# Rounding the first out-projection tile ahead of the last head's norm, with the last head's chunk at the end of the sums

## What was changed

ScalarE rounds the first weight tile (`out_high(0)`) ahead of the last head's square, not after its root. VectorE makes the low part of chunk 10 and of the first quarter of the tile ahead of the last head's mean, and the other three quarters between the mean and `head_out`. TensorE sums 15 chunks of one half, then 15 of the other, and then chunk 11 of both; it waits for chunk 11 ahead of the last six products of a pair of halves. The number of operations and their sizes stay.

```diff
--- before.py
+++ after.py
@@ -990,10 +990,10 @@
                         mix_high(c)
                 if h == 0:
                     act.activation(zF[:, Z_MO:Z_MO + 6], zF[:, Z_MO:Z_MO + 6], ACT.Sigmoid).then_inc(hn_gate, 1)
+            out_high(0)
             ml_square(HEADS - 1)
             mix_high(10)
             ml_root(HEADS - 1)
-            out_high(0)
             mix_high(11)
             out_high(1)
 
@@ -1193,8 +1193,8 @@
                 dve.wait_ge(mix_hi_made, MIX.index(c) + 1)
                 tt(mix_part[1][:, c], mix_raw[:, c], mix_part[0][:, c].bitcast(F32), ALU.subtract).then_inc(mix_lo_made, 1)
 
-            def out_low(t):
-                for q in range(4):
+            def out_low(t, quarters=range(4)):
+                for q in quarters:
                     dve.wait_ge(out_hi_made, 4 * t + q + 1)
                     cols = slice(1024 * q, 1024 * q + 1024)
                     tt(out_lo[(Y_OUT + t) % 2][:, cols], ring_flat[(Y_OUT + t) % 2][:, cols],
@@ -1568,10 +1568,11 @@
 
 
             modulation_late(3).then_inc(mod_made, 1)
+            mix_low(10)
+            out_low(0, range(1))
             ml_mean(HEADS - 1)
-            mix_low(10)
+            out_low(0, range(1, 4))
             head_out(11, m_rs)
-            out_low(0)
             mix_low(11)
             out_low(1)
 
@@ -2228,15 +2229,14 @@
                     hi, lo = (t[:, :].rearrange("p (c n) -> p c n", c=KC) for t in (out_hi[x], out_lo[y % 2]))
                     for m in range(2):
                         pe.wait_ge(prod_out, i * 4 + (2 * x + m + 3))
-                        for b in range(2):
+                        for b, c in [(b, c) for b in range(2) for c in MIX[:-1]] + [(b, MIX[-1]) for b in range(2)]:
                             out, cols = bank(2 * m + b, 0, (256, T - 256)[b]), slice(256 * b, (256, T)[b])
-                            for c in MIX:
-                                if c == 11:
-                                    pe.wait_ge(mix_lo_made, KC)
-                                wc = slice(P * m, P * m + P)
-                                mm(out, hi[:, c, wc], mix_part[0][:, c, cols], start=c == MIX[0], stop=False)
-                                mm(out, hi[:, c, wc], mix_part[1][:, c, cols], start=False, stop=False)
-                                ins = mm(out, lo[:, c, wc], mix_part[0][:, c, cols], start=False, stop=c == MIX[-1])
+                            wc = slice(P * m, P * m + P)
+                            if c == MIX[-1] and b == 0:
+                                pe.wait_ge(mix_lo_made, KC)
+                            mm(out, hi[:, c, wc], mix_part[0][:, c, cols], start=c == MIX[0], stop=False)
+                            mm(out, hi[:, c, wc], mix_part[1][:, c, cols], start=False, stop=False)
+                            ins = mm(out, lo[:, c, wc], mix_part[0][:, c, cols], start=False, stop=c == MIX[-1])
                         ins.then_inc(prod_made, 1)
 
             pe.wait_ge(sq_used, 2 * KC)
```

## The program it belongs to

```python
h = rms(h) * gain * sigmoid(o_pre)                 # _mlstm, per head
mix = concatenate([o_gla, o_ml, o_s5], -1) @ w_out # 2048 x 2048
x = x + g1[:, None] * mix
h = rms(x, norm_gain[1]) * (1 + sc2) + sh2
x = x + g2[:, None] * peer(h, wq, keys, u, v)      # 16384 experts, top 16 of 8 heads
```

## Where the time went without the edit

| | before |
|---|---|
| median of three runs | 4469.44 us (4465.87 to 4478.98) |
| time of the profiled execution | 4459.9 us |
| span of the profiled execution | 4458.2 us |
| TensorE (PE) busy | 4313.8 us, 97% |
| VectorE (DVE) busy | 2859.9 us, 64% |
| ScalarE (ACT) busy | 1276.9 us, 29% |
| GpSimd (POOL) busy | 959.8 us, 22% |
| PE's share of the chain that ended last | 92% |
| mean granted TensorE clock | 0.965 |

### One profiled run, no edit

One profiled execution on the slowest core, in us unless ns is written; L12 is line 12 of the kernel. 1 busy time (PEld: TensorE's weight loads), 2 busy tenths in 40 slices (PEclk: granted clock), 3 DMA queues, 4 the chain that ended last, 5 costly groups with the idle time before them and its releaser, 6 DMA issues.

```text
span 4458.2 us, 70608 instructions
## 1 busy us (share of the span) xinstructions
PE 4313.8 (97%) x29748; PEld 3989.2 (89%) x29748; DVE 2859.9 (64%) x3898; ACT 1276.9 (29%) x1431; POOL 959.8 (22%) x619
## 2 busy tenths in 40 slices
PE   6999999999989699999999999999999999999997
PEld 3777777776679699999999999999999999999997
DVE  2488212313453522888888588887787788888885
ACT  2000101211122112333444444443333333333332
POOL 1000000001100000000000222226777455545420
PEclk8999999997779899999999999999999999999998
DMA  9111211117752222566666588889999999989983
GB/s 385 45 57 57 81 50 62 57 57 256 281 209 101 73 76 85 184 207 203 202 206 206 196 318 326 320 308 374 389 379 391 328 334 327 334 323 330 331 320 146
DMA packets 248785, 993.99 MB, mean 223 GB/s; under 512 B 42921, under 2 KB 127337, under 8 KB 168729
## 3 DMA queue, kind: packets, MB, share of 16 engines
q1 hardware_dynamic: 152376, 652.83, 41.1%
q0 software_dynamic: 48320, 279.88, 16.4%
q10 hardware_dynamic: 47904, 58.74, 3.6%
HBM read 917.71 MB, written 73.64 MB: 222 GB/s over the span
## 4 chain that ended last, share of the span: by engine, by line
PE 92%; DMA 4%; DVE 3%; issue 1%; POOL 1%; ACT 0%; SPq 0%; DVEq 0%; ACTq 0%; POOLq 0%
PE PS L2258 13%; PE PS L2259 13%; PE PS L2260 13%; PE PS L2128 12%; PE PS L2347 6%; PE PS L2349 6%; PE PS L2348 6%; PE PS L2131 5%; PE PS L1892 2%; PE PS L2237 2%; PE PS L2239 2%; PE PS L2238 2%; PE PS L2321 1%; DMA arena<-in_w_ada 1%; PE PS L2212 1%; PE PS L2168 1%
## 5 line engine op out<-in xcount | busy, mean ns | idle before, releaser
L2258 PE MATMUL PS<-h_hi,blk_hi 128*128 128x256 f32 (+1 forms) x4608 | 1376.3, 299 | 41.7 <-DVE h_lo L1633 32.3
L2259 PE MATMUL PS<-h_lo,blk_hi 128*128 128x256 f32 (+1 forms) x4608 | 1366.5, 297 | 0.0
L2260 PE MATMUL PS<-h_hi,blk_lo 128*128 128x256 f32 (+1 forms) x4608 | 1366.2, 296 | 0.0
L2258 PEld LDWEIGHTS PS<-h_hi,blk_hi 128*128 128x128 f32 x4608 | 876.8, 190 | 44.9 <-issue 22.1
L2259 PEld LDWEIGHTS PS<-h_lo,blk_hi 128*128 128x128 f32 x4608 | 877.4, 190 | 0.0
L2260 PEld LDWEIGHTS PS<-h_hi,blk_lo 128*128 128x128 f32 x4608 | 876.7, 190 | 0.0
L1639 DVE TENSOR_TENSOR blk_lo<-arena,blk_hi 128x2048 fp32r<-128x2048 f32 x272 | 623.3, 2292 | 265.2 <-ACT blk_hi L1022 263.7
L744 POOL DMA_INDIRECT arena<-in_peer_v,attw x256 | 475.5, 1858 | 829.5 <-DVE arena L1755 750.9
L2347 PE MATMUL PS<-co_hi,ev_hi 128*128 128x320 f32 x2048 | 634.6, 310 | 7.1 <-DVE ev_lo L1789 6.6
L2348 PE MATMUL PS<-co_lo,ev_hi 128*128 128x320 f32 x2048 | 634.0, 310 | 0.0
L2349 PE MATMUL PS<-co_hi,ev_lo 128*128 128x320 f32 x2048 | 634.0, 310 | 0.0
(11 more groups left out here) (438 smaller groups left out, 4751.1 us busy)
## 6 DMA issues: line engine op xcount, KB each, us to landing
arena<-in_peer_ut SPq DMA_DIRECT2D x256, 1024.0 KB, 5.3
arena<-in_peer_v SPq DMA_DIRECT2D x256, 512.0 KB, 7.1
arena<-in_w_ada SPq DMA_DIRECT2D x48, 2048.0 KB, 9.3
arena<-in_w_f SPq DMA_DIRECT2D x17, 2048.0 KB, 8.2
activation_scratch<-arena ACTq DMA_DIRECT2D x128, 160.0 KB, 7.5
gate_scratch<-arena ACTq DMA_DIRECT2D x10, 2048.0 KB, 14.0
arena<-activation_scratch SPq DMA_DIRECT2D x32, 640.0 KB, 8.9
arena<-gate_scratch SPq DMA_DIRECT2D x32, 640.0 KB, 11.7
```

The lines of the kernel that those rows point to most:

```text
L2258: mm(out, hi[:, c], h_part[0][:, c, cols], start=c == 0, stop=False)
L2259: mm(out, hi[:, c], h_part[1][:, c, cols], start=False, stop=False)
L2260: ins = mm(out, lo[:, c], h_part[0][:, c, cols], start=False, stop=c == KC - 1)
```

## A guess before measuring

TensorE was taken as the limit, idle 11.8 us before the out-projection, then busy without a gap; starting about 7.3 us earlier should carry to the end, the clock giving or taking about 1 us: 4462 us, range 4454 to 4470.

## Measured

The kernel needs nearly the same time, 0.21% less.

The median fell from 4469.07 to 4460.23 us over 14 runs of each kernel (4456.96 to 4478.98 before, 4449.62 to 4465.48 after): ratio 0.9979, 95% interval 0.9970 to 0.9989, or 9.4 us less (4.9 to 13.4 by the interval). TensorE now waits 4.4 us ahead of the first out-projection product, where it waited 11.8 us.

The account below looks back on a forecast made before the run.

Parts of the forecast that it names:

- The size: At the first out-projection product: TensorE starts about 7.3 us earlier, near 1295.3 not 1302.66, giving 4462 us, 0.16% less.
- One quarter fits ahead of the mean: On VectorE before the last head's mean: chunk 10's low part and one 1.16 us quarter fit into 2.38 us idle.
- ScalarE's move delays nothing: On ScalarE ahead of the last square: rounding the first weight tile fits into 12.67 us of idle time.
- The feared case: At ScalarE's last square: late weights make square, mean and norm queue behind 3.9 us of rounding; time about 4473 us.
- The last head's chunk comes in time: In the out-projection: chunk's low part ends near 1302.1, wanted near 1308 after 90 products; about 6 us of slack.
- The clock: At the out-projection's start: TensorE's clock, 0.92 in the first 17 us and 1.00 later, takes or gives about 1 us.

## Looking back

### Why the prediction was right, and where it was off in detail

**The main cause.** The gain is the earlier start of the out-projection: TensorE's wait for the low part of the first weight tile fell from 11.8 to 4.4 us, because VectorE makes that part around the last head's mean and no longer behind the last head's whole norm. When that start was put back by 7.5 us, with reciprocals of an unused tile on VectorE and the rest of the change kept, the kernel took 4471.95 us beside 4471.76 us of the kernel before (ratio 0.9997, 0.9983 to 1.0011). The moves on ScalarE and VectorE without TensorE's new order took 4460.64 us (0.9980, 0.9965 to 0.9995); timed in the same rounds as the kernel with the start put back, they were 9.8 us faster by the means (about 3 to 16 us at 95%). The whole change stands at 0.9979 (0.9970 to 0.9989).

**The size: foreseen as 7.3 us, 4462 us in all.** Counted from the start of the last head's square, the first product came 7.41 us sooner (15.01 us became 7.60). The medians of the whole change differ by 8.8 us and the ratio by 9.4 us, whose interval of 4.9 to 13.4 us holds the 7.4. The forecast was added up from durations of the kernel before, and they hardly changed with the move: four quarters took 4.63 us in one piece before, and 1.22 + 3.49 us in two pieces after.

**One quarter fits ahead of the mean: foreseen, and it did, with nothing to spare.** VectorE was idle for 2.38 us ahead of the mean. Now chunk 10's low part and one quarter stand there, 1.89 us of work, and 0.44 us of the room went to waiting for ScalarE's high part of chunk 10. The quarter ends at 1283.65 us, the sum of squares at 1283.66, and the mean starts at 1283.70. That start lies 0.04 us after the sum, as it lay 0.03 us after it in the kernel before (1290.32 + 0.53 to 1290.88):

```profile
1290.32 0.53 PE L2158 MATMUL PS<-arena,ones 128*128 128x64 f32 x2
1290.88 0.69 DVE L1505 TENSOR_SCALAR arena<-PS 128x512 f32<-128x512 f32 x1 [2.38 <-PE PS L2158]
```

**ScalarE's move delays nothing: foreseen, and it did not.** The rounding of the first tile waits for the weights' transfer and still ends at 1273.77 us, 6.7 us before the last square. The feared case, weights landing so late that the square queues behind the rounding, did not come up. Made alone, this move is worth nothing: 4470.54 us (0.9999, 0.9990 to 1.0009), since VectorE's own list, and not ScalarE's result, held the start. But VectorE's move needs it, as the lists show, though no run tried that move without it: VectorE's first quarter would wait for a rounding that stands behind the root, the root waits for the mean, and the mean stands behind that quarter.

**The last head's chunk comes in time: foreseen with some 6 us of slack, measured 7.2.** The low part of chunk 11, whose norm now follows the first tile's low part, ends 6.75 us after the first product, and the new order wants it 13.99 us after it. What the forecast did not ask was whether the new order is needed for that. In the runs here it was not: with the moves on ScalarE and VectorE and the old order, the chunk came 0.1 us before it was wanted in the one profile, TensorE did not wait for it there, and the time was the same within the interval. The new order alone gave 0.9996 (0.9984 to 1.0007). It is a margin, not a source of the gain.

**The clock: put at about 1 us either way.** In both kernels the first products run at a granted clock of 0.50, 1.2 GHz of 2.4, and then at 1.00. It is not the wait that brought the clock down: it was 0.50 already from 1272.5 us on in the changed kernel, and from 1278.5 us on before, while TensorE still ran small products (64x128 and 64x1). Four stretches of the changed kernel: small products, the wait, the start of the out-projection and what follows (length, then busy us and counts of TensorE, its weight loads, VectorE, ScalarE and GpSimd, then granted clock, DMA share and GB/s):

```profile
1272.50:1279.00 6.50, 6.50 (x32) 6.49 (x31) 6.15 (x9) 1.26 (x2) 0.00 (x0) 0.50 0.22 93
1283.70:1288.00 4.30, 0.00 (x0) 0.00 (x0) 4.30 (x6) 0.68 (x1) 0.76 (x2) 0.50 0.52 127
1288.10:1292.20 4.10, 4.10 (x19) 4.10 (x20) 4.07 (x2) 0.00 (x0) 0.00 (x0) 0.50 1.08 387
1293.00:1295.40 2.40, 2.40 (x22) 2.40 (x22) 1.46 (x3) 2.13 (x3) 0.00 (x0) 1.00 1.14 483
```

The slow products take 0.21 us each and the fast ones of the same size 0.12. Before, 14 products passed before the first fast one, after 20. Six more at 0.09 us are 0.6 us, and from the first product to the first of the expert layer it took 232.7 us before and 233.4 after. The expert layer's first product, before and then after:

```profile
1535.37 0.55 PE L2258 MATMUL PS<-h_hi,blk_hi 128*128 128x256 f32 x1 [22.03 <-DVE h_lo L1633]
1521.51 0.55 PE L2258 MATMUL PS<-h_hi,blk_hi 128*128 128x256 f32 x1 [21.05 <-DVE h_lo L1634]
```

With the moves on ScalarE and VectorE and the old order of the sums, where the wait is the same 4.4 us, 14 passed again, so this term looks like scatter and not like a price of the change; there is one profile of each kernel. With the start put back by 7.5 us it was 29; the 15 more than before are some 1.4 us of that kernel's time. The Trainium skill, page "TensorE: Matmul & The Clock Gate", section "What's actually happening", says that the number of slow products at a start varies from run to run. These counts agree, 14 and 20 behind the same wait of 4.4 us in two kernels.

**What one profile hides.** The profiled executions differ by only 3.1 us (4458.2 and 4455.1 us), although the start is 7.4 us sooner by its own wait and 14.6 us sooner in absolute time. The stage behind it, from the expert layer's first product to the end, took 2922.8 us in the profile before and 2933.6 after; with TensorE's order alone it took 2936.2, with ScalarE's move alone 2942.6, with the moves on ScalarE and VectorE 2938.6, with the start put back 2934.6. None of the kernels changes an instruction there. The profile before was the shortest of the six in that stage, and only the medians show the gain.

### What to carry to other kernels

When a busy TensorE waits once for a chain on another engine, read which item of that engine's list it needs, and what stands ahead of that item without being needed first; moving that item forward brought back 7.4 of the 11.8 us here. Fill the engine's idle time ahead of a critical step with just the piece that fits (here 1.9 us of work in 2.4 us of room, with 0.4 us of it spent waiting for an input), and put the rest right behind that step. Judge it by the wait itself and by the distance from an event ahead of the change: with single executions scattering by over 10 us (4456.96 to 4478.98 us for the kernel before), a gain of 0.2% is not to be seen in two spans.

### What the runs showed of the hardware that was not expected

The number of products at half speed after the wait did not follow the length of the wait: 14, 14 and 18 products after 11.8 us of waiting, 20 and 14 after 4.4 us, 29 after 12.0 us, where the slow stretch lasted about 6 us with TensorE busy without a gap. The clock had fallen before the wait, while the profile still counted TensorE as busy with small products (6.50 of 6.50 us at 0.50). The expert layer's stage, with the same instructions in every kernel, took 2922.8 to 2942.6 us in six profiled executions, a scatter of 20 us.
